# Filter activations loaded in two contiguous pieces, and eight unread identity products before each turn's `second` step

### What does this kernel compute?

```python
h = jnp.sin(fr[0] * (feats @ w1 + b1))
h = jnp.sin(fr[1] * (h @ w2 + b2))                 # hidden activations, one row per position
h = (h @ w3).reshape(L, HY_ORDER, 2, D_HY)         # taps
h = h * jnp.exp(-t[:, None] * deltas[None, :])[:, None, None, :]
circ = jnp.concatenate([h_fwd, zeros, h_bwd[:0:-1]], axis=0)
k_f = jnp.fft.rfft(circ, axis=0)
...
z = x1 * fft_long_conv(v, k_f[:, 0], p['hy_bias'][0])
z = x2 * fft_long_conv(z, k_f[:, 1], p['hy_bias'][1])
```

### What was edited?

The hidden activations change their order of positions: row tile `rt` of before is now every 34th column from `rt`. The load becomes one contiguous piece for each half, the memsets of the zero part become two instead of four, and the products read their weights with a stride of 34 columns. The tables follow (positions of the context rows change with them). A table `FILL` gives a number of products of the identity by itself, written to a bank that the next real product overwrites. It has entries for `second`, step 0, of turns 0 to 7 alone, so the loops added elsewhere are empty, and there only the order of two waits changes, and one wait for three early loads is added.

```diff
-FILLED = {"mlp": 3, "act_c": 5, "hyena": 9}
+FILLED = {"mlp": 3, "act_c": 5, "hyena": 7}
...
                     for way in range(2):
-                        half = slice(way * HY_FH, way * HY_FH + HY_FH)
-                        to, of = by_position(early["hidden"][half]), by_position(d["hidden"])
-                        sp.dma_start(to[:, 0:32, half], of[:, 0:32, half]).then_inc(loaded, 16)
-                        sp.dma_start(to[:, 32 + way], of[:, 32 + way]).then_inc(loaded, 16)
+                        at = slice(way * POS_HALF, way * POS_HALF + POS_HALF)
+                        sp.dma_start(early["hidden"][way * HY_FH:way * HY_FH + HY_FH, at], d["hidden"][:, at]).then_inc(loaded, 16)
...
-                for n, part in enumerate((upper[:, :33, :HY_FH], upper[:, 32, HY_FH:], lower[:, :32, HY_FH:], lower[:, 33])):
+                for n, part in enumerate((early["hidden"][HY_FH:, :POS_HALF], early["hidden"][:HY_FH, POS_HALF:])):
                     nc.gpsimd.memset(part, 0.0).then_inc(filled, 1)
...
+FILL = {('second', 0, 0): 8, ('second', 0, 1): 8, ('second', 0, 2): 8, ('second', 0, 3): 8, ('second', 0, 4): 8, ('second', 0, 5): 8, ('second', 0, 6): 8, ('second', 0, 7): 8}
...
+                    if (stage, j, f_turn if stage in ("taps", "f_first", "f_second") else turn) in FILL:
+                        for _ in range(FILL[stage, j, f_turn if stage in ("taps", "f_first", "f_second") else turn]):
+                            pe.matmul(bank[:, :P], ident[:], ident[:], start=True, stop=True)
...
-                            last = pe.matmul(four(bank)[:, q], hidden[:, rt * P:rt * P + P],
+                            last = pe.matmul(four(bank)[:, q], hidden[:, rt:POS:ROW_TILES],
                                              w3[:, f_order(order, turn)], start=True, stop=True)
...
-        feats[:, rt * P:rt * P + P] = np.concatenate([t[:, None], np.cos(angle), np.sin(angle)], 1).T
+        feats[:, m * ROW_TILES + rt] = np.concatenate([t[:, None], np.cos(angle), np.sin(angle)], 1).T
```

More of the change, by code:

```diff
@@ L979, in _ @@
                 pool.wait_ge(x_gated, NB * CT)
-                upper, lower = by_position(early["hidden"][HY_FH:]), by_position(early["hidden"][:HY_FH])
-                for n, part in enumerate((upper[:, :33, :HY_FH], upper[:, 32, HY_FH:], lower[:, :32, HY_FH:], lower[:, 33])):
+                for n, part in enumerate((early["hidden"][HY_FH:, :POS_HALF], early["hidden"][:HY_FH, POS_HALF:])):
                     nc.gpsimd.memset(part, 0.0).then_inc(filled, 1)
@@ L1008, in chunk @@
                 def chunk(c):
-                    pe.wait_ge(wada_loaded[c], 16)
                     if c:
                         pe.wait_ge(chunk_copied, c)
+                    for _ in range(FILL.get(("chunk", c), 0)):
+                        pe.matmul(ada_sums[:, :P], ident[:], ident[:], start=True, stop=True)
+                    pe.wait_ge(wada_loaded[c], 16)
                     for k in range(KM):
@@ L1020, in mlp @@
                     s, w = POS_BLOCKS[b]
+                    if n >= 4:
+                        pe.wait_ge(scaled, n - 3)
+                    for _ in range(FILL.get(("mlp", n), 0)):
+                        pe.matmul(banks[:, n % 4, :P], ident[:], ident[:], start=True, stop=True)
                     if layer == 1:
                         pe.wait_ge(sine_done, flat.index((0, b)) + 1)
-                    if n >= 4:
-                        pe.wait_ge(scaled, n - 3)
                     pe.matmul(banks[:, n % 4, :w], (w2 if layer else w1)[:], feats[:, s:s + w],
@@ L1041, in turn @@
                     first, count = TILE_BLOCKS[b]
-                    pe.wait_ge(row_scaled, first + count)
                     if n == 2:
@@ L1046, in turn @@
                         pe.wait_ge(value_ready, n - 2)
+                    for _ in range(FILL.get(("turn", b, k), 0)):
+                        pe.matmul(norm_banks[:, n % 3, :P], ident[:], ident[:], start=True, stop=True)
+                    pe.wait_ge(row_scaled, first + count)
                     for t in range(count):
@@ L1109, in gate_products @@
                                       start=True, stop=True).then_inc(gate_mm, 1)
+                pe.wait_ge(loaded, 48)
+                for _ in range(FILL.get("begin", 0)):
+                    pe.matmul(banks[:, 0, :P], ident[:], ident[:], start=True, stop=True)
                 pe.wait_ge(mlp_loaded, 64)
@@ L1439, in batch @@
                         if turn is None and j == 0:
-                            pe.wait_ge(filter_loaded, 16 * 7)
+                            pe.wait_ge(filter_loaded, 16 * 5)
                         if j == 0 and f_ct(order, turn, ct):
@@ L1487, in batch @@
                             last = pe.matmul(ctx_bank[:, 1, P * half:P * half + P],
-                                             hidden[:, POS_LAT + half * P:POS_LAT + half * P + P],
+                                             hidden[:, 32 + half:POS:ROW_TILES],
                                              w3[:, f_order(order, turn)], start=True, stop=True)
@@ L1659, in batch @@
                         if turn is None and j == 0:
-                            dve.wait_ge(filter_loaded, 16 * 7)
+                            dve.wait_ge(filter_loaded, 16 * 5)
                         if j == 0 and f_ct(order, turn, ct):
@@ L2300, in context_tables, with context_rows @@
     return forward.transpose(1, 0, 2, 3), np.stack([back_re, back_im], 1)
+def context_rows(tile):
+    m = np.arange(P)
+    return 64 * tile + m % 64 + SEQ_CTX * (m // 64)
 def filter_tables():
@@ L2313, in filter_tables @@
         else:
-            length, n = SEQ_CTX, 128 * (rt - 32) + m
+            length, n = SEQ_CTX, context_rows(rt - 32)
         pos = np.where(n < length, n, 2 * length - n).astype(f32)
@@ L2459, in layout @@
         "filter_first_table": filter_first.astype(f32), "second_table": second.astype(f32), "back1_table": back1.astype(f32),
-        "ctx_forward_table": ctx_forward.astype(f32),
+        "ctx_forward_table": np.stack([ctx_forward.transpose(1, 0, 2, 3).reshape(2 * P, 2, P)[context_rows(tile)]
+                                       for tile in range(2)], 1).astype(f32),
     }
```

### Where does the old version spend its time?

The page is one execution under the profiler, slowest core; times in us unless marked ns, Lnnn a source line. Parts: engine busy times, 40 slices in busy tenths (PEclk is TensorE's granted clock), DMA queues, the critical chain, the costliest instruction groups (busy, mean ns, idle before and its releaser), DMA issues. The chain is left out here.

```text
span 1401.8 us, 21063 instructions; the slowest of 8 cores (1374.9 to 1401.8 us)
## 1 busy us (share of the span) xinstructions
PE 1256.7 (90%) x7984; PEld 1066.8 (76%) x7984; DVE 898.9 (64%) x1460; ACT 712.2 (51%) x1272; POOL 405.9 (29%) x343
## 2 busy tenths in 40 slices
PE   5588999999999986599999998999878989999997
PEld 2376777777777674487869786878768879999996
DVE  5678469469469492445546644565443798999853
ACT  4563551542542742356757674666555445554541
POOL 4354323322332340031313212220214354232211
PEclk9689999999999997799999999999998899999999
DMA  8640021012011059865676857685743332444460
GB/s 262 182 155 31 16 72 69 15 61 73 22 57 63 21 128 266 251 205 182 197 220 194 227 170 222 185 238 152 231 135 98 144 105 88 142 147 151 155 206 33
DMA packets 125460, 195.17 MB, mean 139 GB/s; under 512 B 16622, under 2 KB 87662, under 8 KB 121710
## 3 DMA queue, kind: packets, MB, share of 16 engines
q1 hardware_dynamic: 116720, 158.63, 37.6%
q10 hardware_dynamic: 8640, 35.20, 8.0%
HBM read 146.63 MB, written 46.96 MB: 138 GB/s over the span
## 5 line engine op out<-in xcount | busy, mean ns | idle before, releaser
L1606 POOL TENSOR_TENSOR early<-early,home 128x512 f32<-128x512 f32 x64 | 85.3, 1337 | 312.6 <-ACT early L1554 312.4
L1875 PE MATMUL tail_banks<-tail_in_hi,tail_w_split 128*128 128x272 f32 (+1 forms) x656 | 148.8, 317 | 0.9 <-POOL tail_w_split L2055 0.9
L1055 PE MATMUL in_banks<-xh_rest,in_w_hi 128*128 128x512 f32 (+2 forms) x384 | 138.2, 360 | 0.0
L1055 PE MATMUL in_banks<-xl_rest,in_w_hi 128*128 128x512 f32 (+2 forms) x384 | 135.2, 352 | 0.0
L1055 PE MATMUL in_banks<-xh_rest,in_w_lo 128*128 128x512 f32 (+2 forms) x384 | 135.2, 352 | 0.0
L481 ACT ACTIVATE padded<-in_banks 128x384 f32<-128x384 f32 (+1 forms) x78 | 33.1, 468 | 164.0 <-PE in_banks L1055 74.4
L1875 PEld LDWEIGHTS tail_banks<-tail_in_hi,tail_w_split 128*128 128x128 f32 x656 | 112.6, 189 | 1.1 <-issue 1.0
L1875 PE MATMUL tail_banks<-tail_in_lo,tail_w_split 128*128 128x272 f32 (+1 forms) x328 | 103.9, 317 | 0.0
L1411 PE MATMUL conv_bank<-hy_spectrum,early 128*128 128x128 f32 x512 | 73.5, 296 | 23.1 <-DMA hy_spectrum<-swap_first_dram 21.2
L2146 DVE SCALAR_TENSOR_TENSOR ffn_hidden<-grid,tail_early,ffn_hidden 128x256 f32<-128x256 f32 x176 | 87.3, 496 | 10.5 <-ACT grid L2016 5.0
L1445 PEld LDWEIGHTS filter_bank<-early 128*128 128x128 f32 x512 | 64.8, 197 | 34.0 <-issue 26.8
(11 more groups left out here) (270 smaller groups left out, 3256.1 us busy)
## 6 DMA issues: line engine op xcount, KB each, us to landing
swap_f_first_dram<-hy_sent SPq DMA_DIRECT2D x64, 256.0 KB, 5.5
f_spectrum<-swap_f_first_dram SPq DMA_DIRECT2D x64, 256.0 KB, 4.8
swap_first_dram<-hy_sent SPq DMA_DIRECT2D x64, 256.0 KB, 3.8
hy_spectrum<-swap_first_dram SPq DMA_DIRECT2D x64, 256.0 KB, 4.9
tail_early<-w_up_in SPq DMA_DIRECT2D x29, 512.0 KB, 3.9
in_w_whole<-w_in_in SPq DMA_DIRECT2D x20, 512.0 KB, 3.6
home<-x_rows_in SPq DMA_DIRECT2D x17, 512.0 KB, 7.9
pre_dram<-in_result SPq DMA_DIRECT2D x8, 1088.0 KB, 5.4
```

The source lines that it names most:

```text
L1055: last = pe.matmul(by_tile(out, b), weight[:, u, k], in_block(first, rest, b, k), start=(k == 0 and j == 0), stop=(k == KM - 1 and j == 2))
L1606: nc.gpsimd.tensor_tensor(swapped[:, j % 2], swapped[:, j % 2], f_im[:, 4 * j:4 * j + 4], ALU.mult).then_inc(cross_ready, 1)
L1875: last = pe.matmul(out, weight[:, slot, i], value(k), start=(first and i == 0 and j == 0), stop=(final and i == tiles - 1 and j == 2))
```

### What were the times without the change?

| what | us |
|---|---|
| three runs | 1386.09, 1400.72, 1404.84 (median 1400.72) |
| the profiled execution | 1403.6 |
| its span, slowest core (core 6) | 1401.8 |
| span of the other cores | 1374.9 to 1394.8 |
| TensorE busy | 1256.7 (90%) |
| VectorE busy | 898.9 (64%) |
| ScalarE busy | 712.2 (51%) |
| GpSimd busy | 405.9 (29%) |
| TensorE's wait for the swap ahead of `second` (L1411) | 21.2, in five waits |

### Faster or slower?

The edit cost 5.0% of the run time.

The changed kernel takes 1474.5 us (median of 4 runs, 1463.9 to 1498.1) against 1396.3 us before (4 runs). The ratio is 1.0496, 95% interval 1.0363 to 1.063: slower by about 5%, where 1393 us was predicted.

A forecast was written before the change was run, and what follows sets the result against it. TensorE was taken to bound the Hyena stage, with DMA queues ahead of it. The terms, 1400.7 - 1 - 8 + 4 - 1, gave about 1395 us; the spread of earlier runs made it 1393 us, range 1379 to 1405 us.

The forecast's parts named there:

- strided weight loads cost next to nothing: Weight reads of the filter taps: strided loads nearly free, 198 ns against 192 ns in this kernel's transposes.
- the fills: Ahead of `second`: eight products take 1.14 us, costing about 4 us in all, in turns 0, 1, 3 and 5.
- waits of 2.97 to 6.64 us: Ahead of `second` in turns 2, 4, 6 and 7: these waits swallow the added products.
- A higher clock: Products after the shorter waits, kept at clock by the added products: 1 us allowed back.
- the loads: SyncE's queue: two contiguous loads replace strided ones blocking 10.99 and 2.95 us; tables start some 10 us earlier.
- The 8 us expected in the gap before the first `f_second`: Of TensorE's 19.20 us gap there, 8 us estimated gained from the earlier tables and cleared queue.
- the gap before the taps: The 11.1 us gap gives back 1 us at most, since VectorE's work and a barrier hold the start.

### Why was the prediction wrong?

**The main cause of the slowdown.** The changed kernel reads the weights of the filter taps with a step of 34 columns, and for a plain f32 product that makes each weight load 342 ns instead of 192 (medians). Eight records of the taps in a row then take 2.11 us instead of 1.06, and all 512 take 132.3 us of TensorE instead of 69.1. Before the change TensorE was busy for 434 to 450 of the 480 us from 560 to 1040 us, depending on the core, so nearly all of it is lost time: with the same loads and fills, but the weights read from neighbouring columns, the kernel took 1.0065 times as long as before (1410.9 us), where the whole change took 1.0496 times as long (1474.5 us).

**The step that failed: "strided weight loads cost next to nothing".** The prediction took this from the strided transposes of the kernel before (198 against 192 ns). The rows were real and the operation was the wrong one. The same strided data, written as plain products with the identity instead of transposes, loaded in 312 and 314 ns instead of 196 and 194. Sixteen steps tried on the taps showed 192 ns for neighbours, 198 for step 2, 263 for step 3 and 313 to 369 ns for each of the steps tried from 4 to 34. The Trainium skill says why such a limit is likely: by "Advanced Engine Details and Errata", section "SBUF Cachelines", a read needs at least two hits on a 16-byte line to run at full rate. Step 2 in f32 still has two elements in a line and is free, step 4 has one and pays; for plain products the run agrees. The transposes at steps 16 and 32 have one element in a line too and load in 196 and 194 ns; no run shows why they do not pay. The Trainium skill's "SBUF — State Buffer", section "Door 1: The DMA port swizzle", puts the free stride at 4 elements of f32; here step 4 took 330 ns, so the measurement decides for 2.

**A term that was mis-sized: the fills.** The prediction costed eight products at 1.14 us from a row of eight. In the records an f32 product counts twice: the 256 products of the taps stand as 512, the eight fills of a turn as sixteen, with 2.03 us. All fills take 17.7 us. They were also to hide in waits of 2.97 to 6.64 us for the swap ahead of `second`, which were read from the slowest core, where they add up to 21.2 us; the other seven cores wait 1.1 to 9.0 us in all eight turns together. The fills added alone made the kernel before 0.79% slower (interval 0.44 to 1.13%), about 11 us where 4 had been put down. A higher clock was to give 1 us of that back: the `second` products did get shorter, 66.7 to 68.2 us over the eight cores with the fills alone against 68.7 to 73.5 us, and the kernel was slower all the same.

**What held in kind: the loads.** SyncE's queue is blocked for 1.09 us instead of 10.99 and 2.95 us, and the second table is issued at 510.27 us where the old loads still blocked the queue. The 8 us expected in the gap before the first `f_second` came out at 6.1 us on the profiled cores (19.20 to 13.12 us) and at 3.3 us by the median of the eight cores (17.1 to 13.8 us), and the gap before the taps gave back 1.1 us, where 1 at most had been allowed.

Where the last product of `back2` begins, at the end of the Hyena stage, shows the parts without the tail behind it (us, median of the 8 cores of one profiled execution each):

| kernel | last `back2` product starts | against before |
|---|---|---|
| before | 1064.0 | |
| fills alone | 1081.5 | +17.5 |
| layout and loads alone | 1121.2 | +57.2 |
| fills and loads, weights from neighbouring columns | 1073.6 | +9.6 |
| the whole change | 1136.4 | +72.4 |

By the second line the fills cost the median core all of the 17.6 us that they are busy. The fourth against the second line, -7.9 us, stands for what the contiguous loads bring while nothing is paid for them in the reads; it is from one execution of each, in which the cores lie up to 21 us apart, and the times of these two kernels differ by 1.4 us alone (1410.9 and 1412.3 us), so a gain of this size is not shown. The fifth against the fourth, +62.8 us, is the strided read, three times that spread.

**What stays open.** The trace terms add to 51.0 of the 60.3 us between the profiled slowest cores. Nearly all of the rest stands in the tail: from the start of the last `back2` product to the end the slowest core of the changed kernel took 324.0 us, one other 323.6, the remaining six 313.4 to 315.9, and the slowest core before 315.0. The slowest core ran there at a lower granted clock than others of the same run. The rows of 1160 to 1180 us, slowest core first (busy us of PE, PEld, DVE, ACT and POOL, then clock, DMA share, GB/s):

```profile
1160.00:1180.00 20.00, 20.00 (x92) 18.86 (x92) 19.61 (x34) 5.96 (x8) 8.89 (x5) 0.81 0.32 106
...
1160.00:1180.00 20.00, 20.00 (x104) 18.82 (x104) 19.68 (x26) 5.97 (x8) 11.34 (x5) 1.00 0.30 106
```

Both cores are equally busy there. Why one is granted 0.81 and the other 1.00 was not tried.

### What carries over to other kernels?

Before a layout change moves a stride from a transfer into a weight read, take the cost of the stride from the same operation: a transpose's strided load says nothing about a plain product's. Here a gain of 8 us at most in a load that runs once was paid for by a read that runs 256 times with 250 ns more each (63 us). And an unread product is free only where every core waits at that place; the slowest core's waits are not the others', and the time follows whichever core is then slowest.

### What did the runs show of the hardware that was not expected?

A plain f32 product (128x128) with its weights at one of the steps tried from 4 to 34 columns loads them in 313 to 369 ns, at step 1 or 2 in 192 to 198 ns; transposes of strided tiles (steps 16 and 32) load in 194 to 196 ns, the same tiles as plain products in 312 to 314 ns. The penalty is about the same from step 4 to step 34, with no gain at multiples of 16 bytes (step 12 is the slowest, 369 ns). An f32 product leaves two records of weight load and product each, an f32 transpose one, so that writing 384 transposes as products on strided data cost 102 us (1399.4 to 1501.5, one run each).
